# Last head of a chunked mixer kernel: the mLSTM norm's two steps behind the recurrence's first chunk, and one low-part quarter fewer between two joining levels

**Profiler page.** The page is one execution under the profiler, slowest core; times in us unless marked ns, Lnnn a source line. Parts: engine busy times, 40 slices in busy tenths (PEclk is TensorE's granted clock), DMA queues, the critical chain, the costliest instruction groups (busy, mean ns, idle before and its releaser), DMA issues.

```text
span 556.4 us, 12010 instructions; the slowest of 8 cores (550.1 to 556.4 us)
## 1 busy us (share of the span) xinstructions
PE 533.8 (96%) x4883; PEld 487.5 (88%) x4883; DVE 384.2 (69%) x1017; ACT 309.5 (56%) x646; POOL 43.8 (8%) x73
## 2 busy tenths in 40 slices
PE   7689999899999999999999999999999999998995
PEld 4568899888999889999899998899988999997994
DVE  5776698727628698447875686665789748787584
ACT  5667755327647166561736916296446756572822
POOL 5321100000001001010001100011000101000001
PEclk9899999999999999999999999999999999998799
DMA  7952065740801525300350053230443501454701
GB/s 203 245 169 77 0 176 137 185 128 8 223 1 34 160 54 153 77 1 7 90 153 2 2 157 90 78 76 2 122 116 86 154 1 34 133 158 152 227 1 38
DMA packets 75577, 54.40 MB, mean 98 GB/s; under 512 B 16561, under 2 KB 73728, under 8 KB 75522
## 3 DMA queue, kind: packets, MB, share of 16 engines
q1 hardware_dynamic: 73298, 53.28, 34.8%
q10 hardware_dynamic: 2224, 0.36, 0.4%
HBM read 52.32 MB, written 1.31 MB: 96 GB/s over the span
## 4 chain that ended last, share of the span: by engine, by line
PE 71%; DVE 10%; DMA 9%; ACT 5%; issue 3%; POOL 1%; SPq 1%; POOLq 0%; ACTq 0%; DVEq 0%
PE ps L1650 27%; PE ps L1644 25%; DMA w_raw<-in_w_in 5%; PE ps L2074 2%; PE ps L1949 2%; PE ps L1801 2%; PE ps L2087 2%; PE ps L2068 2%; PE ps L1665 1%; DMA cut<-by_rows 1%; DVE b_inv L1387 1%; DVE block_step L1384 1%; PE ps L1780 1%; DMA b_pairs<-cut 1%; DVE w_lo L1081 1%
## 5 line engine op out<-in xcount | busy, mean ns | idle before, releaser
L1650 PE MATMUL ps<-w_hi,xn_hi 128*128 128x256 f32 x512 | 152.3, 297 | 1.0 <-DVE w_lo L1081 0.7
L1650 PE MATMUL ps<-w_lo,xn_hi 128*128 128x256 f32 x512 | 148.6, 290 | 0.0
L1650 PE MATMUL ps<-w_hi,xn_lo 128*128 128x256 f32 x512 | 148.3, 290 | 0.0
L1081 DVE TENSOR_TENSOR w_lo<-w_raw,w_hi 128x512 fp32r<-128x512 f32 x156 | 100.8, 682 | 8.5 <-ACT w_hi L753 8.3
L1650 PEld LDWEIGHTS ps<-w_hi,xn_hi 128*128 128x128 f32 x512 | 97.7, 191 | 2.1 <-DVE w_lo L1081 0.9
L1650 PEld LDWEIGHTS ps<-w_lo,xn_hi 128*128 128x128 f32 x512 | 97.9, 191 | 0.5
L1650 PEld LDWEIGHTS ps<-w_hi,xn_lo 128*128 128x128 f32 x512 | 97.7, 191 | 0.6
L1644 PE MATMUL ps<-xn_hi,w_hi 128*128 128x512 f32 (+1 forms) x240 | 89.9, 375 | 0.0
L1644 PE MATMUL ps<-xn_hi,w_lo 128*128 128x512 f32 (+1 forms) x240 | 89.4, 372 | 0.0
L1644 PE MATMUL ps<-xn_lo,w_hi 128*128 128x512 f32 (+1 forms) x240 | 89.3, 372 | 0.0
L753 ACT ACTIVATE w_hi<-w_raw 128x2048 fp32r<-128x2048 f32 (+1 forms) x40 | 74.7, 1873 | 9.6 <-DMA w_raw<-in_w_in 8.7
(11 more groups left out here) (337 smaller groups left out, 1034.8 us busy)
## 6 DMA issues: line engine op xcount, KB each, us to landing
w_raw<-in_w_in SPq DMA_DIRECT2D x19, 1024.0 KB, 6.5
w_raw<-in_w_in SPq DMA_DIRECT2D x24, 512.0 KB, 6.0
x_in<-in_x SPq DMA_DIRECT2D x8, 512.0 KB, 8.3
w_raw<-in_w_mem_kv SPq DMA_DIRECT2D x4, 1024.0 KB, 8.2
w_raw<-in_w_out SPq DMA_DIRECT2D x6, 512.0 KB, 6.7
xn_raw<-in_w_out SPq DMA_DIRECT2D x3, 640.0 KB, 7.1
x_in<-in_mem SPq DMA_DIRECT2D x2, 512.0 KB, 6.2
xn_raw<-in_w_out SPq DMA_DIRECT2D x2, 512.0 KB, 9.6
```

What stands on the lines that cost most here:

```text
L1081: ins = dve.tensor_tensor(low, raw_of(s)[at], high_of(s)[at].bitcast(F32), ALU.subtract)
L1650: return pe.matmul(dst, (xh, xh, xl)[term][:, k, :], (wh, wl, wh)[term][:, k, :], start=(j == 0), stop=(j == UNIT - 1))
```

**Timings so far.**

- median of 3 runs: 559.79 us (559.63 to 561.26)
- time of the profiled execution: 558.94 us
- its span, slowest core (core 0): 556.4 us
- spans of the 8 cores: 550.1 to 556.4 us
- PE busy: 533.8 us (96%)
- PE weight loads: 487.5 us (88%)
- DVE busy: 384.2 us (69%)
- ACT busy: 309.5 us (56%)
- POOL busy: 43.8 us (8%)
- mean granted TensorE clock, core 0: 0.986 of full

**Task.**

```python
def reference(x, mem, ...):
    hn = rms_norm(x, norm_g)
    proj = hn @ w_in                      # 1024 x IN_COLS, float32
    (g_q, g_k, g_v, g_a, g_b, g_z, m_q, m_k, m_v, m_i, m_f, m_o, m_z, x_q, x_z) = jnp.split(proj, ...)
    # gated DeltaNet, 6 heads: conv + silu, l2 norms, chunks of 64 with a triangular inverse
    o_gdn = gated_delta_rule(cq, ck, cv, g_log, beta)
    o_gdn = rms_norm(o_gdn, gdn_norm_g) * silu(g_z)
    # mLSTM, 6 heads
    h_ml = mlstm_chunkwise(mq, mk, mv, log_i, log_f) * sigmoid(m_o)
    h_ml = rms_norm(h_ml, mlstm_norm_g) * silu(m_z)
    # memory cross-attention, 4 heads over 256 memory tokens
    o_mem = softmax(xq @ mem_k.T * HEAD_DIM ** -0.5) @ mem_v * silu(x_z)
    h = x + concatenate([o_gdn, h_ml, o_mem]) @ w_out
    return rms_norm(h, final_norm_g)
```

**Change tried.** In the last head, `m_norm(4)` (a 128x1 product that waits for POOL, and a 128x128 product that writes the head's gated output) is taken from behind `m_mean(4)`, ahead of the last joining level, and put behind the DVE steps of chunk 0. The call of `spare` between steps t5 and b6, which in the last head splits one low-part quarter, is left out there; the quarters are counted, so each later call takes the quarter that its predecessor took, and the last of the 32 moves to the next free place. No work is added or removed.

```diff
@@ after_level
                 if l == 5 and h:
                     m_mean(h - 1)
-                if l == 5 and h == GH - 1:
-                    m_norm(h - 1)
                 if l == 5 and following:
                     conv_tap(h + 1, 1, 1)
@@ last_steps
             def last_steps(c):
 
+                if c == 0:
+                    m_norm(MH - 2)
                 if c == 1:
                     m_start(MH - 1)
                     turned_lo(2)
@@ gdn
                 ins.then_inc(S["g_mt"], 1)
                 after_level(h, 5)
 
-                spare(cum, "t5", "b6", 2 if cum else 1)
+                if h + 1 < GH:
+                    spare(cum, "t5", "b6", 2)
                 dve.wait_ge(S["g_a"], ABOVE * h + 3)
```

**Outcome.** The edit hardly moved the run time (-0.31%).

The changed kernel takes 558.0 us (median of 22 runs; the kernel before 559.72 us in as many, alternating with it). The ratio is 0.9969 with a 95% interval of 0.9958 to 0.9980: 1.7 us or 0.3% faster. The profiled execution took 559.11 us; its slowest core, core 3, spans 557.4 us and the others 547.6 to 555.2 us, against 556.4 and 550.1 to 554.8 us before. So in the profiled executions seven cores are spread wider, and the slowest is no better. Over the 21 executions that the ratio counts, the mean of the eight spans is 551.9 us and the slowest core's 555.9 us; in 29 executions of the kernel before, taken beside the experiments, they are 554.2 and 557.7 us.

What follows compares the result with a forecast made beforehand. Where the change acts, PE waits for DVE: 1.8 us off its gap and some 1.2 us from the kept clock give 3.0 us, 559.79 - 3.0 = 556.8 us, range 555.2 to 558.4.

Steps and rivals of the forecast that it cites:

- The number: End of the kernel: 556.8 us, range 555.2 to 558.4; high end only the 1.8 us less a stall.
- The gap ahead of the last joining level: PE's wait for DVE before its part of that level: 1.8 us come off, 2.26 us shrinks to about 0.45.
- The clock: PE from 511 us: if the short gap keeps 2.4 GHz, level's matmuls and last projection products take some 1.2 us less.
- The last unit's end 3.0 us earlier: Last projection unit on PE: shorter gap and kept clock together end it 3.0 us earlier.
- The end moves by as much as the last unit: Last output slots load only after the last unit, so the kernel's end moves by about the loads' 3.0 us.
- A second gap that lets the clock fall: Last mLSTM head's steps on ACT, behind the last load: about 2 us saved by PE expected lost again; no fall priced.
- The strongest way to the other side: Norm and quarter stall the recurrence, clock falls in handover: 1.8 us given back, 560.2 us; within 0.3% 0.15, slower 0.03.

**Why the time fell by 1.7 us and not by 3.**

Where a time of a core is given without its place in the span, it is counted from the start of the last joining level's first matmul group on that core, in the profiled executions. The cores reach that point up to 7 us apart, each by a clock that starts with its own first instruction; the traces don't tie the cores' clocks to one another.

**The main cause.** The change takes 1.8 us of DVE work and waiting from ahead of TensorE's part of the last joining level, and with the shorter gap (0.46 us in place of 2.26) the TensorE clock no longer falls behind it; the handover to the output projection comes 2.75 us earlier on the mean core. Had the end followed, a core that lost the full fall before would have gained up to 5.6 us (1.8 for the gap and 3.84 for the fall, the difference between two cores with the same gap in one execution); 1.7 us arrived in the time. Much of the rest is lost, above all on the slowest core, because ACT takes the high part of the last weight slot ahead of the last mLSTM head's first steps, and the load of that slot doesn't come earlier by as much. With that one high part put behind the mLSTM steps, the changed kernel takes 553.55 us (four runs) in place of 558.0. With the high part behind the mLSTM steps in both kernels, the change is worth 4.2 us (557.74 to 553.55) in place of 1.7.

**The number: inside the range, and in part by luck.** The measured 558.0 us lies near the upper end of 555.2 to 558.4 us. That end was set for a clock gain that doesn't get through and a stall from the displaced steps. The clock gain came at the joining level and the displaced steps cost nothing measurable; what ate the gain was the load, which the prediction took as moving along.

**The gap ahead of the last joining level: right.** The prediction took off 0.66 us of waiting for POOL, half a microsecond of norm and a quarter of 0.6 us, 1.8 us in all. Measured: 2.26 to 0.46 us, 1.80 us. With the norm alone moved the gap is 1.04 us, with the quarter alone left out 1.67 us.

**The clock: right where it was forecast.** The prediction had the fall to 1.2 GHz from 511 us on depend on the length of the gap. In the profiled executions it fell behind the 2.26 us gap on 8 of 8 cores before and on none with 0.46 us or 1.04 us. The link is not strict: behind 1.67 us it fell on five of seven cores, and behind 2.26 us, in the kernel before with the last high part put behind the mLSTM steps, on five of eight. Over the executions that the ratios count, the mean granted clock of a core was 0.994 or more on 32 of 232 cores of the kernel before and on 105 of 168 of the changed kernel. The size of the fall was near what was priced, 1.2 us ahead of the handover and 2 us behind it: between two cores with the same 2.26 us gap in one execution, one with the fall and one without, it was 1.31 us ahead (the last state copied at 7.68 and 6.37 us) and 2.5 us behind. The Trainium skill, "TensorE: Matmul & The Clock Gate", Part 1, says that the clock is cut to half by how busy the engine has been, and that the window in which this is judged is free-running. The traces fit the second point: cores with the same 1.67 us gap, busy for 1.35 and 1.33 of 3 us, held or fell in one execution.

**The last unit's end 3.0 us earlier: right within 0.3 us.** The copy of the last projected state moved from 7.33 to 4.58 us behind the level's start on the mean core, and by 3.1 us for a core that had the full fall.

**The end moves by as much as the last unit: wrong, and this is the step that failed.** The prediction let the last slot's load follow its issue by a constant time. On the mean core ACT took the slot only 1.93 us earlier, for 2.75 us of earlier handover; from the copy of the last state to there it took 10.9 us, where it had taken 10.1 us. On core 3, the slowest, it took 13.4 us after the change, against 10.2 us on core 0, the slowest before, and 11.4 us on core 3 itself before. Two things are seen at once. Loads of two earlier slots, issued from 502.95 us on, were still under way: in the three microseconds ahead of the last two slots' issue the DMA share of core 3 was 0.92 (508 to 511 us), while core 0 before had 0.37 (511 to 514 us). And cores 2 and 3 load in the same stretch of their spans: in 514 to 520 us core 3 got 238 and 211 GB/s at a DMA share of 1.0, and core 2 got the following (the last two figures of a line are DMA share and GB/s):

```profile
514.00:517.00 3.00, 3.00 (x27) 2.87 (x26) 3.00 (x8) 2.79 (x3) 0.00 (x0) 1.00 1.06 329
517.00:520.00 3.00, 3.00 (x27) 3.00 (x28) 2.35 (x6) 1.78 (x1) 0.00 (x0) 1.00 0.98 289
```

From 520 us on, with core 2 through, core 3 got 352 GB/s. In each of the pairs 0-1, 2-3, 4-5 and 6-7, in the profiles of before, of the change and of its two parts, the core that was later at the joining level took the last slot later, counted from that level (16 of 16). Of two cores of different pairs in one execution the later one did so in 68 of 96 comparisons, so being late counts for something by itself, and more beside a partner. "HBM Reference" in the Trainium skill, under Specifications, says that the two cores of a pair share the bandwidth of their HBM; the rates of cores 2 and 3 fit that in kind, if the two spans started together. That the sharing itself made the difference was not tried.

**A second gap that lets the clock fall: not in the sum.** The prediction expected PE to lose its 2 us lead at the mLSTM step, but priced that as waiting alone. On core 3 PE waits 4.16 us there, and the clock then falls for about 7 us (a granted clock of 0.58 over 527 to 532 us and of 0.74 over 532 to 537 us): from the mLSTM step's exponential to the head's last query product it takes 15.4 us, where it takes 13.8 us on cores whose clock holds. So 1.6 us more are lost on the core that sets the time of this execution. Four of eight cores show such a fall, by 0.2 to 1.6 us.

**The strongest way to the other side: it did not happen.** The prediction's rival was that the displaced norm and quarter stall the recurrence, and that the clock falls anyway in the handover. In the handover the clock held on all cores, with 0.77 us of gap. The displaced steps cost nothing measurable: with the last high part put behind the mLSTM steps, cores at full clock end at 42.84 to 42.87 us without the change and at 41.06 to 41.09 us with it, and these 1.8 us are the 1.8 us of the gap.

**What stays open.** The two halves of the change gave ratios of 0.9986 (0.9966 to 1.0007) with the norm's two steps alone and 0.9985 (0.9964 to 1.0006) with the quarter alone; in the time neither is clear of no change by itself. On the mean core the norm's half does most of the work: the mean of the eight spans over the executions that the ratios count is 552.5 us with the norm alone, 553.4 with the quarter alone, 551.9 with both and 554.2 before. How much of the late load is backlog and how much the partner core was not separated. The high part put behind the mLSTM steps is worth 1.9 us in the kernel before, of which the profiled executions explain about 0.7 us.

**What to carry to other kernels.**

A gain upstream is worth what the next resource that others use too lets through: before adding it to the end, look for the transfer that the freed engine will now reach early, and count from its issue, with what is queued ahead of it and what the neighbour core loads at that time. Work that waits for a load should not stand, on an in-order engine, ahead of short steps that a recurrence waits for; moving one such 1.9 us copy behind them was worth 4.45 us here, and 1.9 us in the kernel with the long gap. Where cores differ in phase, line them up by an event that the change can't touch before comparing them: here the mean core gained 2.34 us while the slowest span of the profiled execution grew from 556.4 to 557.4 us.

**What was not expected of the hardware.**

- One and the same gap, 2.26 us, let the TensorE clock fall from 2.4 to 1.2 GHz on five cores and not on three, in one execution of the kernel before with the reordered high part, and the fall alone cost 3.84 us between two of its cores.
- A DMA share of 1.0 stood for 211 to 238 GB/s on one core while its neighbour drew 289 to 329 GB/s, and for 352 GB/s in the stretch in which the neighbour was done, each counted from its own core's start.
